# Projecting the recurrence gates by tokens, together with the other gates

## What was changed

All 32 columns of the gate unit are projected by tokens, in the two groups that the 24 attention gates had. The biases of the recurrence gates join the row of biases that is added by a product with ones. ScalarE copies the eight recurrence columns to SBUF, TensorE turns them to four partitions by 256 tokens with four transposes, which stand behind the first of the four units of the values, and ScalarE copies the turned gates out without a bias. The copy's place is the first 16 elements of `k.std`, which is not in use then.

```diff
-    for i in range(KD):
-        last = mm(k.psum[0:4, 3, 0:T], wt[:, i, 24:28], k.x[:, i, :], i == 0, i == KD - 1)
-        if i == 0:
-            hand_back(last)
-    for i in range(KD):
-        mm(k.psum[0:4, 3, T:2 * T], wt[:, i, 28:32], k.x[:, i, :], i == 0, i == KD - 1)
     for tt in range(2):
-        out = k.psum[:, 2, tt * 24:tt * 24 + 24]
+        out = k.psum[:, 2, tt * 32:tt * 32 + 32]
         mm(out, k.c("ones")[0:1, :], f.p("g_b")[0:1, :], True, False)
         for i in range(KD):
-            last = mm(out, k.x[:, i, tt * P:tt * P + P], wt[:, i, 0:24], False, i == KD - 1)
+            last = mm(out, k.x[:, i, tt * P:tt * P + P], wt[:, i, 0:32], False, i == KD - 1)
+            if tt + i == 0:
+                hand_back(last)
     last.then_inc(*f.pe.mark("gates"))
...
                 if i + tt == 0:
                     hand_back(last)
+        if j == 0:
+            pe.wait_ge(*f.act.at("gate_rows"))
+            for c in range(2):
+                for tt in range(2):
+                    turned = pe.transpose(k.psum[0:4, 3, c * T + tt * P:c * T + tt * P + P],
+                                          f.gate_tok[:, tt, c * 4:c * 4 + 4], k.c("ident"))
+            turned.then_inc(*f.pe.mark("gates_turned"))
     last.then_inc(*f.pe.mark("v"))
...
-    act.activation(f.gate, k.psum[:, 2, 0:48].rearrange("p (t c) -> p t c", t=2), ACT.Sigmoid).then_inc(
-        *f.act.mark("gate"))
-    act.activation(f.gi[0:4, :], k.psum[0:4, 3, 0:T], ACT.Identity, bias=f.p("i_b")[0:4, :])
-    act.activation(f.gf[0:4, :], k.psum[0:4, 3, T:2 * T], ACT.Identity, bias=f.p("f_b")[0:4, :])
+    gates = k.psum[:, 2, 0:64].rearrange("p (t c) -> p t c", t=2)
+    act.activation(f.gate_tok, gates[:, :, 24:32], ACT.Copy).then_inc(*f.act.mark("gate_rows"))
+    act.activation(f.gate, gates[:, :, 0:24], ACT.Sigmoid).then_inc(*f.act.mark("gate"))
+    act.wait_ge(*f.pe.at("gates_turned"))
+    act.activation(f.gi[0:4, :], k.psum[0:4, 3, 0:T], ACT.Copy)
+    act.activation(f.gf[0:4, :], k.psum[0:4, 3, T:2 * T], ACT.Copy)
     act.drain()
```

More of the change, by code:

```diff
@@ L56 @@
 TWO_PI = (6.28125, 1.9350051879882812e-3, float(2 * np.pi - 6.28125 - 1.9350051879882812e-3))
-VEC1 = [("conv_w", 8 * A_CONV), ("a_norm", 4), ("i_b", 1), ("f_b", 1), ("g_b", 24), ("cmp_pos", 32), ("cmp_w2", P),
+VEC1 = [("conv_w", 8 * A_CONV), ("a_norm", 4), ("g_b", 32), ("cmp_pos", 32), ("cmp_w2", P),
         ("q_norm", 4), ("kv_norm", 2), ("ik_g", 1), ("ik_b", 1), ("ln1_g", 16), ("ln1_b", 16), ("ln2_g", 16),
@@ L1461, in __init__ @@
         self.vsw = a.tiles(2, 2 * P)
-        self.gate = a.tiles(2, 24)
+        self.gate, self.gate_tok = a.tiles(2, 24), k.std[:, 0, 0:16].rearrange("p (t c) -> p t c", t=2)
         self.one = a.sb(T)
@@ L1518, in __init__ @@
         self.pe = Steps(sem("even_products"),
-                        "gates v vsw c_tok rows0 rows1 s0 s1 num0 s2 num1 s3 rows2 rows3 num2 num3 "
+                        "gates gates_turned v vsw c_tok rows0 rows1 s0 s1 num0 s2 num1 s3 rows2 rows3 num2 num3 "
                         "hs.sum hid hs.sq cmp_kv cmp_scores cmp_t")
         self.act = Steps(sem("even_activations"),
-                         "gate fl vsw qk sig c_tok rows e0 e1 den0 den1 e2 e3 den2 den3 "
+                         "gate_rows gate fl vsw qk sig c_tok rows e0 e1 den0 den1 e2 e3 den2 den3 "
                          "hs.sq hid_sq hid_tanh cmp_k cmp_exp cmp_t hs.std")
@@ L2812, in first_params @@
     put("a_norm", channels(v["e_a_norm"][0]))
-    put("i_b", v["e_a_i_b"][0][:, None], slice(0, 4))
-    put("f_b", v["e_a_f_b"][0][:, None], slice(0, 4))
-    put("g_b", v["e_b_g_b"][0], slice(0, 1))
+    put("g_b", np.concatenate([v["e_b_g_b"][0], v["e_a_i_b"][0], v["e_a_f_b"][0]]), slice(0, 1))
     put("cmp_pos", v["e_b_cmp_pos"][0].reshape(2, 16, P).transpose(2, 0, 1).reshape(P, 32))
```

## What the kernel has to compute

```python
def _even_mixer(h, w_in, a_conv, a_i_b, a_f_b, a_norm, ...):
    aq, ak, av, ao, ai, af, bq, ..., bg = _split(h @ w_in, EVEN_SIZES)
    ya = _mlstm(aq, ak, av, ao, ai + a_i_b, af + a_f_b, a_conv, a_norm)
    yb = _nsa(bq, bkc, bvc, bks, bvs, bkw, bvw, bg + b_g_b, ...)
    return jnp.concatenate([ya, yb], -1) @ w_out
# in _mlstm: gate(ig) and jax.nn.log_sigmoid(gate(fg)), then a running sum over tokens
# in _nsa:   gates = jax.nn.sigmoid(g_pre)
```

## Where the time went without the edit

| | before |
|---|---|
| time, median of 3 runs | 2330.22 us (2330.14 to 2334.64) |
| the profiled execution's own time | 2334.19 us |
| its span in the trace | 2332.3 us |
| TensorE matmul busy | 2225.5 us (95%) |
| VectorE, ScalarE busy | 492.4 us (21%), 342.0 us (15%) |
| chain that ended last, TensorE's share | 92% |
| mean granted TensorE clock | 0.956 |

### Its profile

One profiled execution on the slowest core, in us unless ns is written; L12 is line 12 of the kernel. 1 busy time (PEld: TensorE's weight loads), 2 busy tenths in 40 slices (PEclk: granted clock), 3 DMA queues, 4 the chain that ended last, 5 costly groups with the idle time before them and its releaser, 6 DMA issues.

```text
span 2332.3 us, 26353 instructions
## 1 busy us (share of the span) xinstructions
PE 2225.5 (95%) x10308; PEld 1757.5 (75%) x10308; DVE 492.4 (21%) x1056; ACT 342.0 (15%) x773; POOL 101.4 (4%) x132
## 2 busy tenths in 40 slices
PE   8978899999878999999999999999999999999998
PEld 6755788888756788877777886877687778867776
DVE  0336310012452200021000463100110015530001
ACT  1113210001111100020000351100110013511001
POOL 0000000000000000000000070000000001600000
PEclk9965999999879999999999999999999999989999
DMA  6410244444202344434444421544464444124443
GB/s 256 149 37 0 73 145 153 153 135 134 93 35 67 114 153 153 150 130 129 151 153 143 148 71 57 178 153 153 145 218 153 153 149 140 63 68 158 153 153 117
DMA packets 81584, 299.47 MB, mean 128 GB/s; under 512 B 9120, under 2 KB 9248, under 8 KB 81248
## 3 DMA queue, kind: packets, MB, share of 16 engines
q1 hardware_dynamic: 80352, 293.87, 38.1%
q0 software_dynamic: 1152, 4.45, 0.5%
HBM read 296.98 MB, written 1.05 MB: 128 GB/s over the span
## 4 chain that ended last, share of the span: by engine, by line
PE 92%; DVE 5%; ACT 1%; issue 1%; DVEq 1%; DMA 0%; ACTq 0%; SPq 0%
PE psum L284 46%; PE psum L469 12%; PE psum L266 10%; PE psum L724 7%; PE psum L1674 5%; PE psum L2161 3%; PE psum L441 2%; PE psum L425 2%; PE psum L1558 1%; PE psum L2479 1%; PE psum L350 1%; PE psum L1622 1%; PE psum L404 0%; DVE sq L578 0%; DVE x L582 0%
## 5 line engine op out<-in xcount | busy, mean ns | idle before, releaser
L284 PE MATMUL psum<-h,ring 128*128 128x256 f32 x2976 | 654.7, 379 | 0.0
L284 PEld LDWEIGHTS psum<-h,ring 128*128 128x128 f32 x2976 | 565.1, 190 | 105.7 <-issue 32.5
L284 PE MATMUL psum<-x,ring 128*128 128x256 f32 x1728 | 391.4, 384 | 17.9 <-ACT x L2510 7.1
L284 PEld LDWEIGHTS psum<-x,ring 128*128 128x128 f32 x1728 | 332.8, 193 | 66.5 <-issue 16.3
L266 PE MATMUL psum<-hid,ring 128*128 128x256 f32 x1024 | 231.1, 379 | 0.0
L266 PEld LDWEIGHTS psum<-hid,ring 128*128 128x128 f32 x1024 | 194.6, 190 | 26.5
L469 PE MATMUL psum<-ring,hid 128*128 128x512 f32 x448 | 201.4, 592 | 0.0
L523 ACT ACTIVATE hid_act<-psum 128x256 f32<-128x256 f32 x88 | 33.8, 384 | 783.1 <-PE psum L284 729.0
L469 PEld LDWEIGHTS psum<-ring,hid 128*128 128x128 f32 x448 | 85.1, 190 | 83.2 <-issue 80.4
L538 DVE TENSOR_TENSOR hid<-psum,hid_act 128x256 f32<-128x256 f32 x56 | 23.8, 425 | 568.8 <-ACT hid_act L523 568.8
L469 PE MATMUL psum<-ring,space 128*128 128x512 f32 x256 | 112.3, 592 | 0.0
(11 more groups left out here) (328 smaller groups left out, 1620.7 us busy)
## 6 DMA issues: line engine op xcount, KB each, us to landing
ring<-in_weights SPq DMA_DIRECT2D x552, 512.0 KB, 3.3
space<-in_gains POOLq DMA_DIRECT2D x6, 512.0 KB, 4.5
const<-in_consts SPq DMA_DIRECT2D x1, 1493.0 KB, 11.0
x<-in_x SPq DMA_DIRECT2D x1, 1024.0 KB, 4.9
out<-x SPq DMA_DIRECT2D x2, 512.0 KB, 2.6
space<-in_params POOLq DMA_DIRECT2D x2, 509.5 KB, 4.5
space<-in_params SPq DMA_DIRECT2D x1, 659.0 KB, 12.0
space<-in_positions SPq DMA_DIRECT2D x1, 128.0 KB, 13.7
```

Of the source, the lines that this page charges most:

```text
L284: last = pe.matmul(out, unit[:, i, :], rhs[:, i, :], start=(i == 0), stop=(i == KD - 1), skip_group_check=True)
```

## Measured

New time over old: 0.9966, so close to no change.

The changed kernel takes 2323.01 us (median of 8 runs, 2315.57 to 2325.55) against 2330.18 us (8 runs, 2320.92 to 2334.64): the ratio is 0.9966, with a 95% interval of 0.995 to 0.9981, so 0.34% faster. (This ratio is not the quotient of the two medians, which is 0.9969; the ratios further down lie up to 0.0006 off those quotients.)

What follows compares the result with a forecast made beforehand. The prediction took TensorE to bound the kernel where the change acts, and summed -7.07 + 0.1 + 1.0 to 1.9 to -5.1 to -6.0 us. It forecast 2324.3 us, with 8 chances in 10 of 2321.0 to 2327.0 us.

Steps and rivals of the forecast that it cites:

- What bounds the stretch: From the first tile at 9.77 us to 112 us TensorE bounds the kernel; weights are no limit, ScalarE's copy causes no wait.
- The removed products, 7.07 us: In the gate projection, removing sixteen products with four weight columns and 256 moving columns saves 7.07 us on TensorE.
- 32 columns for 24: In the two token groups, paced by weight loads, 32 moving columns instead of 24 cost 0 to 0.2 us more.
- The transposes, 1.0 to 1.9 us: Four added TensorE transposes, two rows each: eight rows cost 1 us at full clock, 1.9 us at half.
- The dip, staying and catching the transposes: Clock dip to 0.50 behind the token groups, 3.4 us long, costing 1.7 us, stays and catches the transposes.
- The alternative that the clock eats the gain later: Small products between 150 and 250 us get less clock: about 2332 us; chances within 0.2%: 0.21, slower: 0.05.
- The sum: Whole edit: -7.07 + 0.1 + 1.0 to 1.9 = -5.1 to -6.0 us; -7.7 us if the dip goes.

## Review

### Why the prediction came out near the measured time, and where a step missed

**The main cause.** The change takes the sixteen products with four weight columns, 7.00 us from their start to that of the next product, off a stretch in which TensorE has no idle time, and puts 0.43 us of transposes there. That stretch, from the first gate product to the first tile behind the values, went from 26.87 to 20.33 us, 6.54 us less, against the 7.2 us between the medians (2330.18 and 2323.01 us). With the same sixteen products put back into the changed kernel, into a place that nobody reads, it took 2329.79 us, 0.9996 of the time before (0.9982 to 1.0011). With them run after the recurrence gates were through on ScalarE it took 2329.41 us (0.9994), so the earlier chain on ScalarE gave nothing; with the transposes moved eight products later, and that chain with them, the kernel took 2321.36 us and the gain stayed (0.9953, 0.9936 to 0.9971).

**What bounds the stretch: right.** The forecast said that TensorE bounds it and that weights and ScalarE do not. No wait appeared in the changed kernel up to the 4.5 us on ScalarE that also stood there before. (The forecast dates the first tile to 9.77 us; TensorE starts at 7.07 us, which changes nothing here.)

**The removed products, 7.07 us: right.** They cost 7.00 us start to start, and 7.00 us again in both kernels that ran them once more, in their old place and behind the values. A product with four weight columns saves nothing on the moving side: the 32 rows of the sixteen, of 256 moving columns, are 0.22 us each, and so are the rows of the tiles with all 128 weight columns (sixteen rows between the evictions at 16.36 and 19.81 us of the kernel before, 3.45 us).

**32 columns for 24: right.** Sixteen rows took 1.97 us with either. So the moving columns do not pace them; the loads of 128 weight columns do, as the forecast had it, by the rows of the weight loads, which fill 1.86 of the 1.97 us (no run tested this by itself). The Trainium skill, page "TensorE: Matmul & The Clock Gate", section "LDWEIGHTS (loading the stationary operand)", states that the time of a load goes by its columns, not by its rows. The trace agrees that the rows hardly matter: a load of 128 columns took 182 ns with one row (the biases) and 190 ns with 128 rows (the tiles). Fewer columns made it shorter, but far from in proportion: one of four columns with 128 rows took 85 ns (the transposes).

**The transposes, 1.0 to 1.9 us: wrong, the term that was mis-sized.** They cost 0.43 us. The forecast gave each transpose two rows, as a product of two float32 operands has, and counted eight. But the later group of the kernel before that it was sized from (line 1833) was four transposes in four rows (two groups of heads by two halves of the tokens), one row each: that each product shows as two rows does not hold for transposes. The price of a row was right, about 0.23 us at half clock and so half of that at full, against 0.11 us measured; the count was double. The upper end of 1.9 us also took the transposes to run at half clock, and they ran at 1.00. The Trainium skill, page "TensorE: Matmul & The Clock Gate", section "Part 4: PE-mode transpose", describes a transpose as one MATMUL with the identity as the other operand, and gives about 275 ns for one of 128x128 in bf16 within a kernel; the four float32 rows of this trace show 272 to 273 ns each, overlapped to 0.11 us from start to start (0.43 us over four).

**The dip, staying and catching the transposes: half right.** In the kernel before, the granted clock falls to 0.50 for some 3.4 us behind the two short groups that project gates by tokens, which costs 1.7 us; the forecast kept this dip and let it catch the transposes. It stayed in the trace of the changed kernel, but ran from 41.2 to 44.7 us (the windows of one microsecond at its ends show 0.62 and 0.67) and was over before the transposes at 46.16 us. It is no fixed part of this stretch either. In the profiled runs of both kernels with the products put back, the same token groups are followed by products at a clock of 1.00, and the stretch takes 25.63 and 25.73 us, 1.6 to 1.7 us less than the 26.87 us before and the 0.43 us of transposes together. What TensorE did ahead of it does not decide it alone: with the products put back in their old place, the work ahead is that of the kernel before, but for eight more moving columns, and the dip is missing. What decides it stays open.

**The alternative that the clock eats the gain later: not so in the measured times.** The forecast's way to no gain was that the later stretch of small products gets a lower clock and eats what was saved. The spread of each kernel's runs goes with the mean granted clock: the kernel before took 2334.22 us at 0.956 (median of 9 runs) and 2328.95 us at 0.960 (5 runs). At the three mean clocks that runs of both kernels show, the changed kernel was 6.6 to 8.7 us faster (at 0.960 it took 2322.33 us, 2 runs), about the stretch's own 6.54 us.

The pair of traces shows that the clock does take some back, and gives more elsewhere. Between the dense stretch and the copy that the next tiles wait for (112.3 to 249.4 us before, 105.3 to 244.2 us after) the changed kernel is 1.7 us slower, at a granted clock of 0.58 where the kernel before has 0.60. In the second layer (558.2 to 1044.3 us, 553.3 to 1032.0 us) it is 7.4 us faster, at 0.96 against 0.94, and behind it 1.1 us slower. The six traces come in pairs here: this layer took 486.1 us in both of the kernel before, 478.7 us in both without the sixteen products, and 482.0 us in both with the products put back. So the change may also move the clock of a layer that it does not touch; one or two traces of each kernel cannot say. Whether it makes runs at the lowest clock rarer stays open too: of the kernel before 10 runs of 26 were at 0.955 or 0.956 and without the sixteen products none of 17, but with them put back in their old place there was none of 12 either, and with them put back behind the values 3 of 12.

**The sum.** With the measured terms it is 7.00 us less 0.43 us, 6.57 us saved, against the 6.54 us that the ends of the stretch show. The forecast's 5.1 to 6.0 us was too small by the transposes, and its 2324.3 us lay 1.3 us over the median. That it came this close is in part luck: the kernel before had a median of 2330.18 us in eight runs and of 2332.12 us in 26 others, which is further apart than the miss.

### What to carry to other kernels

Here a float32 product with four weight columns cost as much as one with 128 (0.22 us a row of 256 moving columns for either), so a handful of output channels is cheaper as moving columns beside others that are already paid for, and turned afterwards: 7.00 us became 0.43 us. Where a stretch keeps TensorE busy and nothing else ends late, its own start and end tell the effect of an edit to a tenth of a microsecond (26.87 us in both traces of the kernel before), while whole runs of one kernel are 14 us apart. Read its granted clock beside it, since a dip that came in some kernels' traces and not in others was worth 1.7 us of the same stretch. Count the rows of a transpose in the trace before giving it the price of a product.

### What the runs showed that was not expected

The mean granted clock differs between runs of one program on one core: 26 runs of the kernel before have means from 0.955 to 0.964 and times from 2320.83 to 2334.67 us. The Trainium skill, "TensorE: Matmul & The Clock Gate", "What's actually happening", says that how many products run at the low clock at a kernel's start varies between runs of the same kernel, and that the gate that sets this clock has just two levels. What this case shows of the first is the spread of the means above, over whole executions. On the levels the traces agree, as windows of single microseconds around the edited stretch show 0.50 or 1.00, or a mix where one changes within them.
